# Both output projections of block 1 as three high and low products

**Trace summary.** How to read it: one execution, slowest core, us unless ns; L and a number is a source line. 1 busy time by engine, 2 the same in 40 slices (tenths; PEclk the granted TensorE clock), 3 DMA queues, 4 the chain that set the end, 5 groups by cost and what they waited for, 6 DMA issues and landing times.

```text
span 3261.6 us, 53411 instructions
## 1 busy us (share of the span) xinstructions
PE 3170.0 (97%) x20782; PEld 2897.7 (89%) x20782; DVE 2034.3 (62%) x2076; ACT 1722.2 (53%) x2029; POOL 1457.9 (45%) x587
## 2 busy tenths in 40 slices
PE   8999999999999999999999999999999999999998
PEld 8998999998789989889999999897888888888887
DVE  6544644634534365273644562657899999998997
ACT  4343334433233344644434455546777777777775
POOL 6764687882048655478888763591000000000000
PEclk9999999999999999999999999999999999999999
DMA  6443454554235433335455433356998988988985
GB/s 233 174 148 138 169 182 155 181 181 142 91 135 186 170 142 143 117 143 193 169 183 178 168 142 142 117 191 250 359 355 334 372 345 338 370 339 339 372 342 210
DMA packets 97230, 704.30 MB, mean 216 GB/s; under 512 B 10928, under 2 KB 10928, under 8 KB 11600
## 3 DMA queue, kind: packets, MB, share of 16 engines
q1 hardware_dynamic: 96768, 700.26, 58.0%
q10 hardware_dynamic: 288, 2.10, 0.2%
q0 software_dynamic: 48, 0.13, 0.0%
HBM read 701.40 MB, written 1.05 MB: 215 GB/s over the span
## 4 chain that ended last, share of the span: by engine, by line
PE 84%; DVE 6%; POOL 4%; issue 4%; ACT 2%; DMA 0%; DVEq 0%; POOLq 0%; ACTq 0%
PE bank L638 23%; PE bank L639 23%; PE bank L640 23%; POOL half_lo L600 4%; PE bank L763 2%; DVE kept L2411 2%; PE bank L1109 2%; PE bank L760 1%; PE bank L1253 1%; PE bank L728 1%; PE bank L1299 1%; DVE lent L2498 1%; ACT half_hi L1385 1%; PE bank L1150 1%; PE bank L1271 1%
## 5 line engine op out<-in xcount | busy, mean ns | idle before, releaser
L600 POOL TENSOR_TENSOR half_lo<-ring,half_hi 128x1024 fp32r<-128x1024 f32 x582 | 1457.0, 2510 | 754.9 <-ACT half_hi L1385 751.0
L1385 ACT ACTIVATE half_hi<-ring 128x1024 fp32r<-128x1024 f32 x582 | 612.4, 1057 | 819.4 <-PE bank L640 754.2
L638 PE MATMUL bank<-h_hi,half_hi 128*128 128x256 f32 x2928 | 840.3, 287 | 21.4 <-POOL half_lo L600 17.2
L639 PE MATMUL bank<-h_lo,half_hi 128*128 128x256 f32 x2928 | 832.0, 284 | 0.0
L640 PE MATMUL bank<-h_hi,half_lo 128*128 128x256 f32 x2928 | 831.9, 284 | 0.0
L638 PEld LDWEIGHTS bank<-h_hi,half_hi 128*128 128x128 f32 x2928 | 565.3, 193 | 28.9 <-POOL half_lo L600 16.1
L639 PEld LDWEIGHTS bank<-h_lo,half_hi 128*128 128x128 f32 x2928 | 565.5, 193 | 0.7
L640 PEld LDWEIGHTS bank<-h_hi,half_lo 128*128 128x128 f32 x2928 | 565.4, 193 | 0.0
L1836 ACT ACTIVATE expert_parts<-ring 128x1024 fp32r<-128x1024 f32 x336 | 337.3, 1055 | 113.6 <-PE bank L640 113.6
L638 PE MATMUL bank<-expert_parts,h_hi 128*128 128x512 f32 x896 | 357.5, 399 | 4.4 <-DVE expert_parts L2582 2.0
L640 PE MATMUL bank<-expert_parts,h_hi 128*128 128x512 f32 x896 | 351.7, 392 | 0.0
(11 more groups left out here) (397 smaller groups left out, 5663.5 us busy)
## 6 DMA issues: line engine op xcount, KB each, us to landing
ring<-stream SPq DMA_DIRECT2D x327, 1024.0 KB, 4.8
ring<-experts SPq DMA_DIRECT2D x168, 1024.0 KB, 6.6
kept<-experts SPq DMA_DIRECT2D x112, 1024.0 KB, 7.0
lent<-experts SPq DMA_DIRECT2D x56, 1024.0 KB, 6.9
lent<-mem ACTq DMA_DIRECT2D x2, 1024.0 KB, 6.2
con<-consts SPq DMA_DIRECT2D x1, 1505.0 KB, 12.0
kept<-x_in SPq DMA_DIRECT2D x1, 1024.0 KB, 4.9
kept<-mem SPq DMA_DIRECT2D x1, 1024.0 KB, 16.3
```

Of the source, the lines that this page charges most:

```text
L600: nc.gpsimd.tensor_tensor(half_lo[:, h % HALVES, :], ring[:, u % RING, s * HALF:(s + 1) * HALF], half_hi[:, h % HALVES, :].bitcast(F32), A ...
L638: mm(dst, w_hi, x_hi, start=start, stop=False, skip_group_check=shared)
L639: mm(dst, w_hi, x_lo, start=False, stop=False, skip_group_check=shared)
L1385: nc.scalar.activation(half_hi[:, h % HALVES, :], ring[:, u % RING, s * HALF:(s + 1) * HALF], ACT.Copy).then_inc(hi_ready, 1)
```

**Old kernel.**

| | before |
|---|---|
| median of three runs | 3263.91 us (3263.03 to 3266.26) |
| the profiled execution | 3263.38 us, span 3261.6 us |
| TensorE matmul busy | 3170.0 us, 97% of the span |
| VectorE busy | 2034.3 us, 62% |
| ScalarE busy | 1722.2 us, 53% |
| GpSimd busy | 1457.9 us, 45% |
| granted TensorE clock, mean | 0.991 |
| chain that ended last, PE's share | 84% |

**Task.**

```python
for layer in range(DEPTH):                       # DEPTH = 2
    x = x + FFN_HALF * swiglu(rms_norm(x, norm_g[layer, 0]), ffn_w13[layer, 0], ffn_w2[layer, 0])
    h = rms_norm(x, norm_g[layer, 1])
    if layer < N_A_LAYERS:                       # layer 0: gate_b * conv(gate_c * xt), 768 channels
        y_mix, q_mem = short_conv_mixer(h, conv_w_in[layer], conv_w[layer])
    else:                                        # layer 1: causal attention, 6 heads of 128
        ...
        y_mix = causal_mla_attention(q_nope, q_rope, k_nope, k_rope, v)
    y_mem = memory_attention(q_mem, mem, ...)    # 4 heads of 64
    x = x + jnp.concatenate([y_mix, y_mem], axis=-1) @ w_out[layer]     # [256, 1024] @ [1024, 1024]
    x = x + FFN_HALF * swiglu(rms_norm(x, norm_g[layer, 2]), ffn_w13[layer, 1], ffn_w2[layer, 1])
```

**Modification.**

`out0` and `out1` become split units like the others, and are multiplied by `parted`, which was there before for block 2: it takes the input features 0 to 3 with the first half of a unit and 4 to 7 with the second. Its other operand is now a high and a low part, which VectorE makes straight from PSUM with a copy and a subtraction, where before one copy (or one multiplication, in `gate_b`) wrote float32; `gate_b` now multiplies in place in PSUM first. The parts lie in other buffers than `Y_conv` and `Y_mla`. In `out0` the first half of the first unit waits only for the first two of the three pairs of gated tiles, and the second half for all; `out1` still waits for all. ScalarE makes the high halves of the weights between its steps of `opening_by_units`.

The diff:

```diff
--- before.py
+++ after.py
@@ -89,7 +89,7 @@
 
 def is_parted(name):
 
-    return is_split(name) or name == "kv1" or name[:2] in ("br", "wo")
+    return is_split(name) or name == "kv1" or name[:2] in ("br", "wo") or name in ("out0", "out1")
 
 
 def layer_order(l):
@@ -473,7 +473,6 @@
         mem_raw, mem_n = page(3), (page(5), page(9))
         rs_x, rs_m, rs_xx = rs[:, 4 * TOK:5 * TOK], rs[:, 3 * TOK:4 * TOK], rs[:, 5 * TOK:6 * TOK]
         mem_k, mem_v, mem_q = page(10)[:, 4:6, :], page(10)[:, 6:8, :], page(11)[:, 6:8, :]
-        Y_conv, Y_mla = page(5), page(7)
         gate_c, conv_u, conv_y = page(6, CT), padded(7, CT, 2), page(8, CT)
         k_nope, k_rot, k_rope = page(8)[:, 0:6, :], page(8)[:, 6:7, :], page(8)[:, 7:8, :]
         v_mla = tokens(11, MLA_HEADS * VHD)
@@ -491,6 +490,12 @@
 
             return [[a[:, k, :] for k in range(KT)] for a in (hi, lo)]
 
+        mem_parts = [hid_hi[:, i, j * TOK:(j + 1) * TOK] for i in range(2) for j in range(2)]
+        conv_hi = [part(5)[:, k, :] for k in range(CT)] + mem_parts[0:2]
+        conv_lo = [part(11)[:, k, :] for k in range(CT)] + mem_parts[2:4]
+        mla_hi = [part(10)[:, k, :] for k in range(6)] + mem_parts[0:2]
+        mla_lo = [hid_lo[:, i, j * TOK:(j + 1) * TOK] for i in range(2) for j in range(2)] \
+            + [part(10)[:, k, :] for k in (6, 7)] + mem_parts[2:4]
         mem2_hi, mem2_lo = part(9), part(10)
         yx_hi = [a[:, :, :].rearrange("p i (j t) -> p (i j) t", j=2) for a in (hid_hi, hid_lo)]
         yx_parts = ([yx_hi[k // 4][:, k % 4, :] for k in range(KT)], tiles(part(8), part(8))[0])
@@ -939,8 +944,15 @@
                           lambda h: project(None, conv[6:7] if h == 0 else []),
                           lambda: project(None, conv[4:5]))
 
-            pe.wait_ge(y_ready, t.add("y", 1))
-            project(Y_conv, AT["out0"])
+            y_all = t.add("y", 1)
+
+            def conv_in(s):
+                for j in (0, 1):
+                    wait_read(pe, SLOT[conv[7 + j]])
+                if s == 1:
+                    pe.wait_ge(y_ready, y_all)
+
+            project(None, AT["out0"], parts=(conv_hi, conv_lo), ready=conv_in)
             ffn(AT["ffn01"][0], D_FF // 256)
 
             ffn(AT["ffn10"][0], D_FF // 256, lambda: norm(KT, KT, ones))
@@ -1063,7 +1075,7 @@
                     scores(h + 2)
                 values(h)
             pe.wait_ge(y_ready, t.now("y"))
-            project(Y_mla, AT["out1"])
+            project(None, AT["out1"], parts=(mla_hi, mla_lo))
             ffn(AT["ffn11"][0], D_FF // 256)
 
 
@@ -1570,7 +1582,7 @@
             act.wait_ge(sin_in, 1)
             nc.scalar.activation(angle[:, 1:3, :], angle[:, 1:3, :], ACT.Sin).then_inc(sin_ready, 1)
             t.add("x", 1)
-            opening_by_units(gain("norm_g", 2), AT["ffn01"][0])
+            opening_by_units(gain("norm_g", 2), AT["ffn01"][0], AT["out0"])
             ffn_x(AT["ffn01"][0], D_FF // 256)
             def mem2_squares(l=0):
                 act.wait_ge(mem_loaded, 16 * (l + 1))
@@ -1677,7 +1689,7 @@
                 if h + 2 < MEM_HEADS + MLA_HEADS:
                     exps(h + 2)
             t.add("x", 1)
-            opening_by_units(gain("norm_g", 5), AT["ffn11"][0])
+            opening_by_units(gain("norm_g", 5), AT["ffn11"][0], AT["out1"])
             ffn_x(AT["ffn11"][0], D_FF // 256)
 
             for l in range(2):
@@ -2160,9 +2172,18 @@
                     last.then_inc(normed, 1)
                     t.add("norm", 1)
 
-            def mem_attention(Y, early=None, between=None):
-                attention(MEM_HEADS, MEM_HD ** -0.5, None, lambda h: v.tensor_copy(
-                    MEM_HALF(Y[:, CT:, :], h), bank[7][64 * (h % 2):64 * (h % 2) + 64, 0:TOK]), early, between)
+            def put_parts(got, hi, lo):
+
+                did(v.tensor_copy(hi, got))
+                return v.tensor_tensor(lo, got, hi.bitcast(F32), ALU.subtract)
+
+            def mem_put(h):
+
+                r = slice(64 * (h % 2), 64 * (h % 2) + 64)
+                return put_parts(bank[7][r, 0:TOK], mem_parts[h // 2][r, :], mem_parts[2 + h // 2][r, :])
+
+            def mem_attention(early=None, between=None):
+                attention(MEM_HEADS, MEM_HD ** -0.5, None, mem_put, early, between)
 
 
             def gates_apart():
@@ -2231,8 +2252,11 @@
 
                 q = SLOT[conv[7 + j]]
                 dve.wait_ge(unit_done, conv[7 + j] + 1)
-                v.tensor_tensor(Y_conv[:, 2 * j:2 * j + 2, :], two(bank[q % 3]), conv_y[:, 2 * j:2 * j + 2, :],
-                                ALU.mult).then_inc(bank_read[q % 3], 1)
+                pair, got = slice(2 * j, 2 * j + 2), two(bank[q % 3])
+                did(v.tensor_tensor(got, got, conv_y[:, pair, :], ALU.mult))
+                did(v.tensor_copy(part(5)[:, pair, :], got))
+                v.tensor_tensor(part(11)[:, pair, :], got, part(5)[:, pair, :].bitcast(F32), ALU.subtract)\
+                 .then_inc(bank_read[q % 3], 1)
 
             def beside_head(h):
                 if h == 0:
@@ -2247,7 +2271,7 @@
                 if h == 3:
                     gate_b(1)
 
-            mem_attention(Y_conv, lambda: conv_in(0), beside_head)
+            mem_attention(lambda: conv_in(0), beside_head)
             gate_b(2)
 
             tick(y_ready)
@@ -2358,10 +2382,9 @@
 
                 dve.wait_ge(o_done, t.add("head", 1))
                 if h < MEM_HEADS:
-                    r = slice(64 * (h % 2), 64 * (h % 2) + 64)
-                    last = v.tensor_copy(MEM_HALF(Y_mla[:, CT:, :], h), bank[7][r, 0:TOK])
+                    last = mem_put(h)
                 else:
-                    last = v.tensor_copy(Y_mla[:, h - MEM_HEADS, :], bank[7][:, 0:TOK])
+                    last = put_parts(bank[7][:, 0:TOK], mla_hi[h - MEM_HEADS], mla_lo[h - MEM_HEADS])
                 last.then_inc(y_ready, 1)
 
             t.add("head0", t.now("head"))
```

**Estimate beforehand.** TensorE was taken to bound both changed stages. The terms -4.6 (`out0`), -4.6 (`out1`), -1.1, +1.3 and +0.45 sum to -8.5 us, perhaps a little more: 3255.2 us, range 3251.5 to 3258.8 us.

**Outcome.** The kernel needs nearly the same time, 0.28% less.

| | before | changed |
|---|---|---|
| median | 3265.06 us (3263.03 to 3266.26, 7 runs) | 3254.74 us (3254.07 to 3259.8, 7 runs) |
| ratio | | 0.9972, 95% interval 0.9963 to 0.9982 |

A forecast was written before the change was run, and what follows sets the result against it.

The forecast's parts named there:

- Each unit of weights 1.15 us shorter: In out0 and out1, a unit falls from 6.90 us to 5.75 us: 4.6 us less for each projection.
- The first half of the first projection's first unit: In out0, it runs while VectorE finishes; the second half may start near 317.4 us, before near 315.6 us: 1.1 us won.
- The forecast's steps for VectorE: Before out0, from 314.34 us: 0.43 copy, about 0.4 subtraction, then 0.69, about 0.5 and 0.69 us for `gate_b(2)`.
- Three subtractions in the heads of layer 0: After heads 0, 1 and 2, each delays the probabilities TensorE waits for: 3 x 0.43 = 1.3 us lost.
- only the subtraction behind the last head shows: In layer 1, VectorE's 0.83 us idle per head takes in a subtraction; only the one after the last head costs, 0.45 us.
- Longer idle times in the heads: They hold TensorE's clock lower through most of one projection: 23 us more, 3270 us at worst; slower overall given 0.04.
- Perhaps a little more gain: At the next network, weight halves are made ahead, so perhaps a little more than 8.5 us is won; no size given.

**Why the time fell by about what was forecast.**

The main cause is TensorE's own time for a product. A unit of weights (1 MB) holds 16 products of a 128x128 weight tile with 256 columns. In float32 a unit takes 6.91 us, so 0.432 us for a product; split, it has 48 float32r matmuls in 5.71 us, 0.119 us each, so the three of a product take 0.357 us. TensorE ran without a gap within the units in either form. A unit falls from 6.90 to 5.69 us in the first projection and from 6.91 to 5.71 us in the second. Over eight units that is 9.6 us, beside a measured fall of 9.1 us (5.9 to 12.1). A fourth float32r matmul for each product lengthened both projections by 15.4 us together and turned the kernel into one that is 6.9 us (3.6 to 9.8) slower than before, with all the rest of the change kept. The Trainium skill, "FP8 and Floating Point Precision", section "TensorE Precision Notes", says that true FP32 takes four passes through the array; the trace agrees roughly, as a quarter of 0.432 us is 0.108 us, beside the 0.119 us of one float32r matmul here. The two are not the same: with four float32r matmuls a unit took 7.76 us, and in float32 6.90 us, so three are cheaper than float32 and four are dearer.

Point by point, with what was forecast in front:

1. **Each unit of weights 1.15 us shorter, 4.6 us for each projection.** Right, slightly too small: 1.21 us and 4.8 us. The 0.12 us step of split units already in the kernel carried over to these. With only the first projection changed the kernel took 4.2 us less (1.3 to 7.2), and with only the second the same.
2. **The first half of the first projection's first unit runs while VectorE still makes its last inputs, and wins 1.1 us net.** Right. From the read of the last head on, these inputs took 3.01 us instead of 1.09 us, 1.92 us more; the half lies in that time. With that half made to wait too, TensorE stood 3.28 us idle and the projection ended 2.86 us later. Net that is 0.94 us. The forecast's steps for VectorE add up to 2.7 us; the copy of a pair of tiles took 0.69 us and not 0.5 us, and there are small gaps between the operations.
3. **Three subtractions in the heads of layer 0 delay the probabilities that TensorE waits for, 3 x 0.43 = 1.3 us.** Wrong in how it came about, and 0.45 us too small; that the number is near is chance. The first two subtractions cost nothing: TensorE's waits for the scaled probabilities were 2.67 and 1.92 us before and after. In both places GpSimd was already at work beside the scaling before the change. The scaling took 4.17 and 2.15 us then, and with the subtraction in front of it 3.72 and 1.70 us, with its end at the same place. The third wait grew from 1.23 to 2.97 us. The last head came 1.75 us later, of which 0.45 us is the subtraction. The other 1.30 us is contention that the change itself brought: since the projection is now split, GpSimd makes its first low half just when VectorE scales the probabilities, and the scaling takes 1.90 instead of 0.62 us. With GpSimd's operation put behind the scaling, it took 0.62 us and the projection ended 1.29 us earlier. The Trainium skill, "SBUF — State Buffer", says in its section "Who interferes with whom" that a VectorE instruction in a two-port mode and a GpSimd instruction lock each other out for a whole instruction. The trace agrees: the two operations of the scaling, 0.62 us alone, began at 306.91 us under GpSimd's and ended at 308.81 us, 0.41 us after GpSimd did, at 308.40 us, which leaves room for one of them behind it. That this scaling runs in such a mode is inferred and not shown.
4. **In layer 1 only the subtraction behind the last head shows, 0.45 us.** Right: VectorE's idle time in a head fell from 0.83 to 0.37 us and the heads kept their pace of about 4.4 us. The whole second projection with what stands in front of it took 24.09 us, and in float32 at the same clock 28.41 us: 4.32 us less, beside 4.15 us forecast.
5. **Longer idle times in the heads might hold TensorE at its lower clock through one projection: 23 us more, 3270 us in the worst case.** The two numbers do not fit together, as 3255.2 + 23 is 3278 us. It didn't come about as a cost of the change: the mean granted clock was 0.988 to 0.992 in 42 executions of the kernel before and 0.990 to 0.992 in 12 of the changed one. Over 900 to 930 us the granted clock was 0.83 before, 0.81 in one trace of the changed kernel and 1.00 in another, so it varies between executions of one program, whose TensorE had been busy for 22.8 and 22.1 us of the 30 us before. Where it was 0.81, TensorE was at 1.2 GHz from 899 to 911 us (granted clock 0.50) and at 2.4 GHz from 914 us on (1.00), and the second projection took 26.85 us, and where it was 1.00, 24.09 us. A difference of that order, 2.8 us in one stage, is why a single trace's span is no measure of this change: it fell by 3.6 us in one trace and by 6.0 us in the other.
6. **Perhaps a little more gain, since the weight halves of the next network are made ahead (about 0.2 us were taken off for it).** Wrong, in the other direction. The next network opened 0.2 us later after each projection (13.17 us before and 13.37 us after, from the last residual to its scale): TensorE waited 0.5 instead of 0.3 us for the high part of the input, as ScalarE now makes a weight half just ahead of it.

Stage by stage the traces give -3.99 us for the first projection, -4.32 us for the second (both at the full clock) and +0.4 us for the two openings, 7.9 us less in all, against 8.5 us forecast and 9.1 us (5.9 to 12.1) measured; a second set of runs gave 11.4 us (6.9 to 15.7). What lies between 7.9 us and the runs is inside both intervals and wasn't resolved. So the forecast of the whole is near partly because errors cancel: 0.4 us more was won in the units, and 0.2 us less by the early half, 0.45 us more was lost in the heads and 0.4 us more at the two openings.

**What to carry to other kernels.**

When an engine runs without a gap, count what one product costs it by the distance between starts, in either form, and multiply; here that term came to 9.6 us less, and all the rest together to 1.7 us more. When work is moved onto GpSimd, look at what VectorE does at that very time, and whether that operation is one that GpSimd slows: the first low half of a newly split weight cost 1.3 us on the critical path until it was placed behind the critical operation. When an input is made in pieces, let the first half of the contraction start on the pieces that are ready: it hid 2.9 us of VectorE's longer chain.

**What the runs showed of the hardware that was not expected.**

- VectorE's scaling of two tiles of 128x256, SBUF to SBUF, took 0.62 us with GpSimd idle and 1.90 us with a GpSimd subtraction of 2.34 us over it. The same engine's reads of PSUM did not lengthen: in the changed kernel the cast of 128x512 at 317.98 us, with GpSimd's subtraction over it, took 0.69 us, as the one at 309.45 us did with GpSimd idle. So the parts made straight from PSUM were not held up, and the scaling beside them was.
- Where the scaling is held up anyway, what is put in front of it is free: with 0.45 us more in front, its end moved by no more than the 0.2 us by which that trace lay later throughout.
- A second VectorE operation lengthened, beside the units of the projections: the low part of the new residual (two operations on 128x256 with two inputs in SBUF) took 0.88 us before, with GpSimd idle, and 2.33 us in the changed kernel, with GpSimd's subtraction over it. It cost nothing there, since VectorE still idled 1.46 us in each unit. The two rows:

```profile
324.47 0.88 DVE L1959 SCALAR_TENSOR_TENSOR h_lo<-kept,par,h_hi 128x256 fp32r<-128x256 f32 x2 [1.00 <-ACT h_hi L1428]
```

```profile
324.57 2.33 DVE L1971 SCALAR_TENSOR_TENSOR h_lo<-kept,par,h_hi 128x256 fp32r<-128x256 f32 x2 [1.20 <-ACT h_hi L1440]
```
